# A fused trunk layer on one core: where the modulation of the first norm is computed, and in which layout it is applied

## What was changed

- The modulation matmuls are packed: the stationary operand is padded to 32 columns (`ccp`), and the eight chunks of the contraction go to four strips of 32 output partitions in turn (`multiply_ada`), two chunks summed in each strip. The 128 x 512 partial sums are copied to SBUF (`pm`).
- For the four blocks ahead of the projection, `pm` is multiplied as the stationary operand by a 0/1 matrix `sel2` that sums the strips; the result is a column: feature on the partition, two values (latent, context). Bias and norm weight are read as columns too (`bcol`, `ncol`). There is no detour through DRAM.
- The norm is applied to x in two steps. x is scaled by 1/rms in place (ScalarE and VectorE by turns), transposed and copied by both engines into `hT`; then scale and shift are applied to `hT` in place with per-partition values, features on partitions, four chunks of 128 features on ScalarE and four on VectorE.
- SyncE issues x first, then the four blocks into four buffers, then `w_first`. The squares start when the first three tiles are there.
- The other eight blocks are loaded and multiplied in the projection: a block after units 3, 7, ..., 31 (into bank 6), its sum over the strips as one matmul with two output rows two units later (bank 7); the units use six banks. The four parts are stored to DRAM after unit 33.
- The fill of `vb` on GpSimd comes after that store.
- In the experts, the path for overfull experts uses other semaphores; its loop is otherwise the same.

The core of the diff:

```diff
+        BLOCKS = (2, 0, 3, 1) + tuple(range(4, 6 * D // BANK))
+        def multiply_ada(n, out, src):
+            for r in range(KD // GROUPS):
+                for j in range(GROUPS):
+                    k = GROUPS * r + j
+                    last = nc.tensor.matmul(out[32 * j:32 * j + 32], ccp[:, k, :], src[:, k, :],
+                                            start=(r == 0), stop=(r == KD // GROUPS - 1))
+            last.then_inc(part_mm, 1)
...
+                for k in (0, 1, 4, 5):
+                    act.wait_ge(mod_ready, 2 if k < 4 else 4)
+                    for cols_n, v in SPANS:
+                        ins = nc.scalar.activation(hT[:, k, cols_n], hT[:, k, cols_n], ACT.Identity, scale=modc[:, 1, k, v:v + 1], bias=modc[:, 0, k, v:v + 1])
...
+                    if t % 3 == 2:
+                        parts(t // 3)
+                        columns(t // 3)
+                parts(3)
+                columns(3)
...
-                    if i >= 8:
-                        pe.wait_ge(proj_evac, i - 7)
+                    if i >= U_BANKS:
+                        pe.wait_ge(proj_evac, i - U_BANKS + 1)
...
+                    n = parts_after(i)
+                    if n is not None:
+                        pe.wait_ge(ada_loaded[n % 2], 32 + 16 * (n // 2))
+                        pe.wait_ge(part_cp, EARLY + n)
+                        multiply_ada(n, bank(6), ring[n % 2])
+                    n = sums_after(i)
+                    if n is not None:
+                        pe.wait_ge(part_cp, EARLY + n + 1)
+                        if n:
+                            pe.wait_ge(mod_evac, n)
+                        nc.tensor.matmul(bank(7)[0:2], sel2, pm[n % 2], start=True, stop=True).then_inc(mod_mm, 1)
```

More of the change, by code:

```diff
@@ L198, in multiply_ada @@
[L198 to L216, removed]
+        xn_act, xn_dve, x_turned1, ht_act, ht_dve = (sem(n) for n in ("xn_act", "xn_dve", "x_turned1", "ht_act", "ht_dve"))
+        sc_act, sc_dve, r_ready = sem("scaled_act"), sem("scaled_dve"), sem("rinv_ready")
+        hT = sb[:, start_h:mark_h].rearrange("p (k t) -> p k t", k=KD)
@@ new lines, in scale_h @@
+                def scale_h(k):
+                    for cols_n, v in SPANS:
+                        ins = nc.vector.tensor_scalar(hT[:, k, cols_n], hT[:, k, cols_n], modc[:, 1, k, v:v + 1], modc[:, 0, k, v:v + 1], ALU.mult, ALU.add)
+                    ins.then_inc(sc_dve, 1)
+                scaled_x(0)
+                scaled_x(2)
+                for t in range(NT):
+                    dve.wait_ge(x_turned1, t + 1)
+                    nc.vector.tensor_copy(hT[:, 4:8, t * P:(t + 1) * P], bank(2 * (t % 2) + 1).rearrange("p (k t) -> p k t", k=4)).then_inc(ht_dve, 1)
+                    if t % 2 == 0 and t + 4 < NT:
+                        scaled_x(t + 4)
+                    if t % 3 == 2:
+                        parts(t // 3)
+                        columns(t // 3)
@@ new lines, in parts, with columns @@
+                def parts(n):
+                    pe.wait_ge(ada_loaded[n], 16)
+                    if n >= 2:
+                        pe.wait_ge(part_cp, n - 1)
+                    multiply_ada(n, bank(4 + n % 2), early[n])
+                def columns(n):
+                    pe.wait_ge(part_cp, n + 1)
+                    for k in range(4):
+                        last = nc.tensor.matmul(bank(6)[:, 8 * n + 2 * k:8 * n + 2 * k + 2], pm[n % 2][:, k * P:(k + 1) * P], sel2, start=True, stop=True)
+                    last.then_inc(mod_mm, 1)
@@ new lines, in _ @@
+                pe.wait_ge(silu_done, 1)
+                for t in range(NT):
+                    if t % 2:
+                        pe.wait_ge(xn_act, t // 2 + 1)
+                    else:
+                        pe.wait_ge(xn_dve, t // 2 + 1)
+                    if t >= 2:
+                        pe.wait_ge(ht_act, t - 1)
+                        pe.wait_ge(ht_dve, t - 1)
+                    for k in range(KD):
+                        last = nc.tensor.transpose(ps[:, 2 * (t % 2) * BANK + k * P:2 * (t % 2) * BANK + (k + 1) * P], x_res[:, t, k * P:(k + 1) * P], ident)
+                    last.then_inc(x_turned1, 1)
+                    if t % 3 == 2:
+                        parts(t // 3)
+                        columns(t // 3)
@@ L445, in program, with parts_after, sums_after @@
         sig_exp, zeros_ready = sem("sig_exp"), sem("zeros_ready")
+        ring = [sb[:, RING_AT + n * KD * BANK:RING_AT + (n + 1) * KD * BANK].rearrange("p (k n) -> p k n", k=KD) for n in range(2)]
+        mrow = sb[:, MROW_AT:MROW_AT + 4 * D]
+        nrow = pin.rearrange("p t n -> p (t n)")[:, 0:D]
+        mrow_in = sem("mod_bias_in")
+        pm = block_of
+        REST = len(BLOCKS) - EARLY
+        EVERY = 4
+        U_BANKS = 6
+        def parts_after(i):
+            n, r = divmod(i - (EVERY - 1), EVERY)
+            return n if r == 0 and 0 <= n < REST else None
+        def sums_after(i):
+            return parts_after(i - 2)
+        assert last_of[3] > EVERY * REST + 2 and CCP_AT + KD * 32 <= after_mlstm_in - 2 * NT * 64
         with nc.Block() as block:
```

267 lines of the change are left out of this document (158 added, 109 removed).

## The program it belongs to

```python
sh1, sc1, g1, sh2, sc2, g2 = jnp.split(mod, 6, axis=-1)   # mod = silu(c) @ w_ada + b_ada, for c and c_ctx
h = rms_norm(x, norm1) * (1 + sc1) + sh1                  # latent tokens by c, context tokens by c_ctx
proj = h @ w_in + b_in                                    # 2960 columns: attention, mLSTM, gates, pooling
...                                                       # three head groups, concat, w_out
x = x + g1 * mixed
h2 = rms_norm(x, norm2) * (1 + sc2) + sh2                 # then the experts, gated by g2
```

## Where the time went without the edit

| | us |
|---|---|
| median of 3 runs | 1674.33 (1672.66 to 1676.68) |
| the profiled execution | 1674.84 |
| its span, first to last instruction | 1673.1 |
| first projection matmul starts | 133.16 |
| TensorE busy in the span | 1438.4 (86%) |
| VectorE, ScalarE, GpSimd busy | 500.3, 301.5, 174.6 |

### Its profile

One profiled execution on the slowest core, in us unless ns is written; L12 is line 12 of the kernel. 1 busy time (PEld: TensorE's weight loads), 2 busy tenths in 40 slices (PEclk: granted clock), 3 DMA queues, 4 the chain that ended last, 5 costly groups with the idle time before them and its releaser, 6 DMA issues. The chain is left out here.

```text
span 1673.1 us, 16395 instructions
## 1 busy us (share of the span) xinstructions
PE 1438.4 (86%) x6629; PEld 973.9 (58%) x6629; DVE 500.3 (30%) x1145; ACT 301.5 (18%) x655; POOL 174.6 (10%) x141
## 2 busy tenths in 40 slices
PE   5798999999988999866779975199999999999940
PEld 1124555555568788755734432197877877977920
DVE  0242136011111666568922246011111111111108
ACT  0310000033001444432511111011111111011003
POOL 0004000000000110025100001401021110110110
PEclk9998999999998999968979987599999999999975
DMA  8767511110013221001060015367696586686424
GB/s 317 251 239 267 94 38 38 38 38 10 17 40 69 30 39 20 21 11 58 2 239 0 0 58 210 140 238 236 203 307 208 194 311 209 219 283 209 125 67 185
DMA packets 118864, 220.69 MB, mean 132 GB/s; under 512 B 37625, under 2 KB 47529, under 8 KB 118637
## 3 DMA queue, kind: packets, MB, share of 16 engines
q1 hardware_dynamic: 106243, 176.91, 32.0%
q0 software_dynamic: 11104, 37.92, 8.1%
q10 hardware_dynamic: 1440, 4.78, 0.8%
HBM read 188.95 MB, written 33.72 MB: 133 GB/s over the span
## 5 line engine op out<-in xcount | busy, mean ns | idle before, releaser
L1654 PEld LDWEIGHTS ps<-sb 128*128 128x128 f32 x2048 | 333.8, 189 | 6.2 <-issue 6.2
L1654 PE MATMUL ps<-sb 128*128 128x192 f32 x2048 | 337.4, 326 | 0.0
L479 PE MATMUL ps<-sb 128*128 128x512 f32 (+1 forms) x576 | 189.5, 491 | 1.9 <-PEq L308 1.9
L482 PE MATMUL ps<-sb 128*128 128x384 f32 (+1 forms) x576 | 173.1, 461 | 0.0
L479 PEld LDWEIGHTS ps<-sb 128*128 128x128 f32 x576 | 95.4, 192 | 96.8 <-issue 96.2
L482 PEld LDWEIGHTS ps<-sb 128*128 128x128 f32 x576 | 108.7, 189 | 63.2
L1225 PE MATMUL ps<-sb 128*128 128x512 f32 x288 | 127.5, 600 | 0.0
L1804 DVE TENSOR_TENSOR sb<-ps,sb 128x192 f32<-128x192 f32 x64 | 22.9, 358 | 316.3 <-ACT sb L1741 316.3
L1671 PE MATMUL ps<-sb 128*128 128x512 f32 x256 | 112.5, 592 | 0.0
L203 PE MATMUL ps<-sb 128*2 128x512 f32 x192 | 88.8, 618 | 25.8 <-DMA sb<-in_w_ada 17.3
L1596 POOL DMA_INDIRECT moe_sum<-sb x32 | 48.2, 1506 | 455.3 <-DVE sb L1813 370.0
(11 more groups left out here) (256 smaller groups left out, 1463.8 us busy)
## 6 DMA issues: line engine op xcount, KB each, us to landing
sb<-in_w_gate SPq DMA_DIRECT2D x16, 2048.0 KB, 8.4
sb<-in_w_up SPq DMA_DIRECT2D x16, 2048.0 KB, 14.0
sb<-in_w_down SPq DMA_DIRECT2D x32, 1024.0 KB, 10.7
sb<-in_w_ada SPq DMA_DIRECT2D x12, 2048.0 KB, 8.0
sb<-in_w_in SPq DMA_DIRECT2D x7, 1536.0 KB, 8.0
sb<-mod_rows SPq DMA_DIRECT2D x6, 1024.0 KB, 11.3
moe_sum<-sb POOLq DMA_DIRECT2D x12, 512.0 KB, 12.9
h_rows<-sb POOLq DMA_DIRECT2D x12, 512.0 KB, 7.3
```

The source lines that it names most:

```text
L479: last = nc.tensor.matmul(bank(i % 8)[0:m, 0:tn], w[:, k, b * m:(b + 1) * m], hT[:, k, t0:t0 + tn], start=(k == 0), stop=(k == KD - 1))
L482: last = nc.tensor.matmul(bank(i % 8)[:, 0:m], hT[:, k, t0:t0 + P], w[:, k, 0:m], start=(k == 0), stop=(k == KD - 1))
L1654: last = nc.tensor.matmul(bank(f % 2)[:, n * CAP:(n + 1) * CAP], gate_w(w_of[odd], n, k, f), xT[:, k, odd * CAP:(odd + 1) * CAP], start=(k ...
```

## Measured

Faster: a run takes 2.5% less time than it did.

| us | before | after |
|---|---|---|
| median of 4 runs each, same chip | 1673.78 (1672.66 to 1676.68) | **1630.41** (1628.68 to 1633.63) |
| span of the profiled execution | 1673.1 | 1628.7 |
| projection starts, ends | 133.16, 494.99 | 54.44, 453.85 |
| mLSTM scan, its first matmul to the next stage's first of 512 columns | 76.33 | 71.51 |

The ratio is 0.9746, 95% interval 0.973 to 0.9761. The forecast was 1632 (1618 to 1653). The sum came out right; three of its terms did not, and their errors nearly cancel. In the spans: the projection starts 78.7 us earlier and lasts 37.6 longer (399.4 for 361.8), the scan is 4.8 shorter, the rest 1.5 longer, for which no run gives a cause: 44.4 us less.

A forecast was written before the change was run, and what follows sets the result against it. From 133.16 us, where the projection starts, TensorE was taken as the bound. 1674.84 - 71.2 (earlier start) + 21.8 (added in the projection) + 7.5 (wait) = 1632.9, 0.5 less against the median: 1632 us, range 1618 to 1653.

The forecast's parts named there:

- New stage: Ahead of the projection: reads, norm and four blocks let it start at 62 instead of 133.16 us, 71.2 us gained.
- column loads: Ahead of the projection: two modulation inputs read as columns on ScalarE's queue add 2.5 us (bounds 0 and 6).
- first group: Ahead of the projection: first three tiles' transposes, one block and its column turn, at the low clock, 12.1 us.
- later groups: Ahead of the projection: two further groups of three tiles' transposes, block and column turn, full clock, 7.15 us each.
- A block in four strips: Each modulation block on TensorE: four strips overlap, 1.8 us with the fill (bounds 6.87 without overlap, 1.72 with four).
- (A): Modulation blocks: strips run one after the other, 6.87 us each instead of 1.8; total 1686, slower than before; chance 4%.
- (B): Modulation blocks: only two strips at once, 1.64 us more in each of twelve blocks; total 1649; chance 16%.
- Added in the projection: Inside the projection: eight blocks 14.4, their sums 6.9, handovers 0.5; 21.8 us, all on the path.
- The wait: Inside the projection: TensorE waits for block 7, queued behind the table copy; 6 us plus 1.5 for the clock.
- Rival (C): First stage, ahead of the projection: stays at the low clock, projection starts at 75, total 1646; chance 14%.
- (D): Blocks in the projection: reads come too late, TensorE waits at each of eight for its 2 MB, no gain; 2%.
- Nothing changes behind the projection: Behind the projection: everything moves by the same amount as the projection; the sum holds no term for it.

The follow-up runs named there:

- copy_last: Changed kernel with the table copy inside DRAM issued behind the last modulation block instead of ahead of the seventh; 1618.12 us, ratio 0.9662.
- no_late: Changed kernel without the eight modulation blocks in the projection, neither loaded nor multiplied; total 2162.15 us, only the projection is read: 361.6 us.

## Looking back

### Why the prediction was right

Right within 1.6 us, by luck in the sum, since its errors cancel: the gain ahead of the projection was put 7.5 us too small, the costs inside it 8.3 too small, and a gain of 3.3 behind it was not seen at all.

- *New stage, 62; measured 54.44.* x came as worked out (18.5; 18.17). The 2.5 us for the column loads failed: they end at 17.60, beside x. Most of the other 5 lies in the first group, put at the low clock from end to end (12.1 us), as in a stretch after 4.4 us of idleness; it took 7.9 (25.42 to 33.33). The low clock was there, but only for the first 15 transposes, some 3 us; the block and the turn behind them ran at 1.92 and 1.05 us as later ones did. It cost 1.3 us, where 5 had been put. The later groups, 7.15 foreseen, repeat at 6.6.
- *A block in four strips, 1.8; measured 1.92.* Scaling the pairs up to four held. By 3.07, the ratio that the Trainium skill ("TensorE: Matmul & The Clock Gate", Part 3: "Packing small matmuls") gives for four row strips, it would have been 2.24; the measurement, 7.05 over 1.92, decides for 3.7. Rivals (A) and (B) fall with it: 7.05 and 3.44 would have been their rows at the full clock. (A)'s price was right in kind: with one strip the kernel is slower than before.
- *Added in the projection, 21.8; measured 25.8* (`copy_last` less `no_late`). Blocks follow at 1.85 us (79.39 to the next unit at 81.24) and sums at 0.95, 22.4 together. The remaining 3.4 were put at 0.5. Nearly 3 of them are seams, the joins of blocks and sums with the units: two units between a sum and a block take 10.52 us (151.39 to 161.91), where two of nine in the earlier trace rows take 10.38, and the pairs with wide units are 0.2 longer likewise, sixteen times in all. About half a us is the low clock at the head of `copy_last`.
- *The wait, 7.5; measured 12.0.* TensorE asked at 125.5, 71.1 us after the projection's start (70.3 foreseen), and block 7 was in after 80.7 (72 to 80 foreseen). Place and cause were right, as `copy_last` and the packets show; the value was taken from the middle of its bounds (1.7 to 9.7) and came out at the end, 9.64. The clock's share was 2.9, not 1.5. That each DMA engine consumes a ring's descriptors in order (the Trainium skill, "DMA: Bandwidth & Descriptors", "Queues, rings and completion order") agrees with it: 9.64 us behind the copy, none ahead of it.
- *Rival (C)*: clock 1.00 in every window from 29 to 50 us. *(D)*: no wait at the seven other blocks.
- *Nothing changes behind the projection*: the step that was never written down. The scan is 4.8 us shorter, the rest 1.5 longer.

### What to carry to other kernels

Packing small matmuls, and the new order of loads and norm around them, were worth 19 and 0 us apart and 43 together: price such edits for the bound that remains when the other is gone, TensorE or the transfers. When loads with a due time are put on a queue, look at what is queued ahead of them: a slow table copy that nobody awaited for long cost 12 us at the first load behind it. A stage that no edit touches can still change, if two engines race in it; compare its groups, and its clock, before a gain is put down to the edit. Where a clock column may be empty, go by the lengths of equal instructions.

### What the runs showed of the hardware

- Four strips of 32 columns, 16 passes at clock 1.00: 1.92 us, against 7.05 in one strip, in either order (1.94).
- VectorE and GpSimd products of two operands in SBUF hinder each other, and the earlier wins: in the ten traces taken up to `no_late`, each of the long VectorE products stands behind a GpSimd product that started 98 to 396 ns ahead, and no short one does. The Trainium skill says so too ("SBUF — State Buffer", "Who interferes with whom": issue order, not the operation's shape, decides who blocks). What the rows add is that it holds itself up: before, GpSimd starts behind L1167, is itself lengthened to 1.15 us, and so stands ahead of the next L1156, step after step.
- A load of 4 KB by single elements of 4 bytes (the norm weight as columns) ended at 17.60 us, beside 387 GB/s of x and modulation blocks, a rate that the kernel before shows without it (387 to 393).
